# Weight chunks in two blocks of 4 KiB rows instead of one block of 8 KiB rows

### What does this kernel compute?

```python
D_MODEL = 2048
D_FF = (8 * D_MODEL // 3 + 127) // 128 * 128      # 5504

def conv_ffn(u, buf, w_up, conv_w, conv_b, w_down):
    S = u.shape[1]
    g, a = jnp.split(u @ w_up, 2, axis=-1)
    ext = jnp.concatenate([buf.astype(g.dtype), g], axis=1)
    gc = conv_b + sum(conv_w[j] * ext[:, j:j + S] for j in range(CONV_WIDTH))
    h = jax.nn.silu(gc) * a
    return h @ w_down, ext[:, -CONV_PAD:]

# trunk
for layer in range(DEPTH):
    u = rms_norm(x, norm_mix[layer])
    if layer % 2 == 0:
        y, (C, n, m) = mlstm_mixer(u, w_mlstm_in[j], ...)
    else:
        y, pbuf = pool_mixer(u, st_pool[j], pos0, w_pool[j], pool_scale[j])
    x = x + y
    u = rms_norm(x, norm_ffn[layer])
    y, cbuf = conv_ffn(u, st_conv[layer], w_up[layer], conv_w[layer], conv_b[layer], w_down[layer])
    x = x + y
out = rms_norm(x, norm_final)
```

### What was edited?

The tensor `weights` is laid out anew by the host, ahead of the launch: of each chunk, the left halves of all 128 rows come first (512 KiB), the right halves after them. A load of a chunk is still one transfer of 1 MiB into the same slot, in which partition p gets row p of both blocks, one behind the other. The last chunk, which was loaded by two transfers of half a row each, is loaded by two transfers of one block each. The mLSTM chunks and the tails stay as they were.

```diff
-              pool_keep=[PADW - NS, D], mix=[FFN0, P, CHUNK], weights=[N_CHUNKS - FFN0 - 2 * N_TAIL, P, CHUNK], tails=[2 * N_TAIL, P, 4 * TAIL])
+              pool_keep=[PADW - NS, D], mix=[FFN0, P, CHUNK], weights=[N_CHUNKS - FFN0 - 2 * N_TAIL, 2, P, FOLD], tails=[2 * N_TAIL, P, 4 * TAIL])
...
                 name, at, n = chunk_source(c)
                 if c == N_CHUNKS - 1:
 
-                    sp.dma_start(slots[slot][:, 0:FOLD], I[name][at][:, 0:FOLD]).then_inc(landed[slot], 16)
-                    sp.dma_start(slots[slot][:, FOLD:], I[name][at][:, FOLD:]).then_inc(final_landed, 16)
+                    sp.dma_start(slots[slot][:, 0:FOLD], I[name][at][0]).then_inc(landed[slot], 16)
+                    sp.dma_start(slots[slot][:, FOLD:], I[name][at][1]).then_inc(final_landed, 16)
+                elif name == "weights":
+                    sp.dma_start(slots[slot].rearrange("p (s n) -> p s n", s=2),
+                                 I[name][at].rearrange("s p n -> p s n")).then_inc(landed[slot], 16)
                 elif c == 0:
                     sp.dma_start(slots[slot][:, FOLD:], I[name][at][:, FOLD:]).then_inc(landed[slot], 16)
                 else:
...
     weights, tails = stream(a["w_pool"][0], a["w_up"], a["w_down"])
+    halves_apart = np.ascontiguousarray(weights.reshape(-1, P, 2, FOLD).transpose(0, 2, 1, 3))
```

More of the change, by code:

```diff
@@ L1484 @@
             "in_gains": gains, "in_bands": k["bands"], "in_pool_old": folded(a["state_pool"][0, c]).reshape(2, PADW, FOLD),
-            "in_pool_keep": np.ascontiguousarray(a["state_pool"][0, c, NS:]), "in_mix": mix_stream(a["w_mlstm_in"][0], a["w_mlstm_out"][0], c), "in_weights": weights, "in_tails": tails})
+            "in_pool_keep": np.ascontiguousarray(a["state_pool"][0, c, NS:]), "in_mix": mix_stream(a["w_mlstm_in"][0], a["w_mlstm_out"][0], c), "in_weights": halves_apart, "in_tails": tails})
     nc = bacc.Bacc("TRN2", target_bir_lowering=False, num_devices=CORES)
```

### What did one profiled run look like?

The page is one execution under the profiler, slowest core; times in us unless marked ns, Lnnn a source line. Parts: engine busy times, 40 slices in busy tenths (PEclk is TensorE's granted clock), DMA queues, the critical chain, the costliest instruction groups (busy, mean ns, idle before and its releaser), DMA issues.

```text
span 1122.1 us, 8970 instructions; the slowest of 8 cores (1117.7 to 1122.1 us)
## 1 busy us (share of the span) xinstructions
PE 798.5 (71%) x3782; PEld 315.2 (28%) x3782; DVE 141.1 (13%) x473; ACT 128.7 (11%) x261; POOL 16.0 (1%) x66
## 2 busy tenths in 40 slices
PE   2289999999993666767656666676666666666665
PEld 2287767423320111212212121321111111221211
DVE  0133431001110101102110000300010102100000
ACT  1162301002000110111110000101010101110000
POOL 0000000000010000000000000000000000000000
PEclk6589999999996999999999999899999999999999
DMA  2886999599999999999999999999999999999997
GB/s 70 221 268 222 333 337 332 202 314 340 345 339 171 337 336 345 345 330 347 341 315 345 338 338 343 340 336 343 343 338 338 342 334 342 341 331 336 342 342 245
DMA packets 50128, 351.94 MB, mean 314 GB/s; under 512 B 5776, under 2 KB 5984, under 8 KB 9896
## 3 DMA queue, kind: packets, MB, share of 16 engines
q1 hardware_dynamic: 49352, 348.36, 93.3%
q0 software_dynamic: 736, 3.01, 1.1%
HBM read 348.09 MB, written 3.31 MB: 313 GB/s over the span
## 4 chain that ended last, share of the span: by engine, by line
DMA 70%; PE 28%; DVE 1%; SPq 1%; ACT 0%; issue 0%; DVEq 0%
DMA ring<-in_weights 44%; DMA late_slot<-in_weights 17%; PE bank L385 15%; DMA ring<-in_tails 5%; DMA x_all<-in_x_all 4%; PE bank L568 3%; PE bank L642 2%; PE bank L643 2%; PE bank L644 2%; PE bank L583 2%; PE bank L681 1%; SPq L326 1%; PE bank L509 0%; PE bank L451 0%; PE bank L774 0%
## 5 line engine op out<-in xcount | busy, mean ns | idle before, releaser
L385 PE MATMUL bank<-ring,uT 128*64 128x512 f32 (+1 forms) x1432 | 342.4, 605 | 143.2 <-DMA ring<-in_weights 128.6
L385 PE MATMUL bank<-ring,hT 128*64 128x512 f32 x568 | 140.0, 613 | 79.8 <-DMA ring<-in_weights 79.8
L385 PEld LDWEIGHTS bank<-ring,uT 128*64 128x64 f32 x1432 | 91.7, 138 | 370.1 <-DMA ring<-in_weights 209.3
L385 PEld LDWEIGHTS bank<-ring,hT 128*64 128x64 f32 x568 | 41.5, 138 | 176.5 <-issue 175.9
L385 PE MATMUL bank<-late_slot,uT 128*64 128x512 f32 (+1 forms) x280 | 66.6, 596 | 28.8 <-DMA late_slot<-in_weights 26.1
L1237 DVE COPY gate_ext<-par_b 128x8 f32<-128x8 f32 (+1 forms) x22 | 3.7, 169 | 418.5 <-PE bank L692 374.8
L953 ACT ACTIVATE tapped<-gate_ext,par_b 128x66 f32<-128x66 f32 x86 | 31.0, 431 | 188.6 <-DVE gate_ext L1239 188.6
L946 ACT ACTIVATE gate_tok<-bank,stat 128x512 f32<-128x512 f32 (+1 forms) x22 | 13.8, 674 | 249.3 <-PE bank L385 249.3
L1244 DVE SCALAR_TENSOR_TENSOR tapped<-gate_ext,par_b,tapped 128x66 f32<-128x66 f32 x172 | 37.9, 282 | 33.3 <-ACT tapped L953 32.6
L642 PE MATMUL bank<-u_high,w_high 128*128 128x282 f32 x128 | 39.2, 307 | 0.0
L385 PE MATMUL bank<-late_slot,hT 128*64 128x512 f32 x120 | 29.1, 602 | 14.2 <-DMA late_slot<-in_weights 14.2
(11 more groups left out here) (220 smaller groups left out, 421.9 us busy)
## 6 DMA issues: line engine op xcount, KB each, us to landing
ring<-in_weights SPq DMA_DIRECT2D x203, 1024.0 KB, 31.9
ring<-in_mix SPq DMA_DIRECT2D x49, 1024.0 KB, 12.3
late_slot<-in_weights SPq DMA_DIRECT2D x46, 1024.0 KB, 31.8
ring<-in_tails SPq DMA_DIRECT2D x14, 768.0 KB, 28.4
early_slot<-in_mix SPq DMA_DIRECT2D x9, 1024.0 KB, 8.5
late_slot<-in_mix SPq DMA_DIRECT2D x4, 1024.0 KB, 8.7
x_all<-in_x_all SPq DMA_DIRECT2D x4, 564.0 KB
c_state<-in_state_c SPq DMA_DIRECT2D x1, 2048.0 KB, 16.5
```

What stands on the lines that cost most here:

```text
L385: m = pe.matmul(out[TW * j:TW * j + TW, 0:rhs[j].shape[-1]], lhs[j], rhs[j], start=first, stop=last)
```

### How fast was the old version?

| what | value |
|---|---|
| time, median of 3 (lowest, highest) | 1154.47 us (1154.29, 1156.41) |
| span of the profiled execution, slowest core | 1122.1 us |
| spans of the 8 cores | 1117.7 to 1122.1 us |
| PE (TensorE matmul) busy | 798.5 us, 71% of the span |
| DVE, ACT, POOL busy | 13%, 11%, 1% |
| moved by DMA | 351.94 MB, mean 314 GB/s |
| share of the busiest DMA queue | 93.3% |

### Did it help?

Change in run time: +1.2%.

The changed kernel takes 1172.80 us (median; 1167.45 to 1177.38), the kernel before beside it 1155.44 us (1154.29 to 1157.22). The ratio of the two is 1.0122, with a 95% interval of 1.0094 to 1.0150: the change makes the kernel slower, by about 14 us by this ratio and 17 us by the medians. The ratios in this document are taken from the executions in which neither half of the chip ran long at a lower granted clock, so they can differ a little from the quotient of the medians.

The account below looks back on a forecast made before the run. The prediction took the kernel to be bound by the stream of weights, where the change acts. Its only term, +0.25% of rate or -2 us, with nothing for further rows, led to 1152.5 us, range 1136 to 1167.

Parts of the forecast that it names:

- What bounds the kernel: Weight loads: their stream sets the time; 262 MB at 339 GB/s is 773 us, so 1% of rate is worth 7.7 us.
- The pace goes by bytes.: Weight stream: row length doesn't change the rate; 6 KiB tails move at 337 GB/s against 339 for 8 KiB rows.
- the term for the rows: Weight loads: the effect of row length on the rate, for which the forecast added no time.
- The rival: Weight loads: fixed 8 ns per row, 2000 more rows per engine, +16 us, 1171 us; slower outcomes together had 0.28.
- The place in memory: Weight loads: placement shifts the rate by a fraction of a per cent; shorter, more evenly spread rows give +0.25%, -2 us.

### Why was the prediction wrong?

The main cause of the outcome is the length of the rows: each row costs a DMA engine 9 ns beside its bytes, and the change doubles their number. In the traces a row of 8 KiB takes 309 ns when nothing delays it and a row of 4 KiB 159 ns, so two of them take 318 ns. The DMA engines are busy all the time in both kernels, and the MLP and pooling stages wait mainly for them. With 4 KiB rows the window 700 to 1080 us shows 329 GB/s instead of 339, with 2 KiB rows 313 to 316, and the times are 1155, 1173 and 1210 us.

- **What bounds the kernel.** The prediction said that the stream of weights sets the time and that 1% of its rate is worth 7.7 us. Held in kind: the stretch from the first load of MLP weights to the final store grew from about 848 to about 867 us. The rate fell by 2.9%, for which that price gives 23 us; the stretch grew by about 20 and the time by 14 to 17. The beginning of the stretch can be part of the difference, as TensorE is busy there without a gap too (in the kernel before up to about 330 us) and doesn't wait for the loads; no run shows how much.
- **"The pace goes by bytes."** This is the step that failed. It compared the tails, whose rows are 6 KiB, with the 8 KiB chunks, found 337 against 339 GB/s, and took the difference for nothing because 18.69 us of one trace can be off by half a microsecond. That the sample could not show an effect was taken as a sign that there was none, and the term for the rows was put at nothing. It measured 9 ns for each further row, 18 us in all. Loading rows of 4 KiB that lie next to each other in memory, 256 bytes apart, cost 1.7% on one chip (334 against 340 GB/s for whole rows) and 1.3% on another. The trace that the prediction was made from had the answer in its single rows: 309 ns for 8 KiB and 234 ns for the 6 KiB of the tails leave 75 ns for 2 KiB and 9 ns for the row itself, without the half microsecond of doubt.
- **The rival.** The prediction named a fixed cost per row, and drew a line through the two rates: 8 ns per row, +16 us, 1171 us. Single rows have 9 ns. The rates of whole windows scatter around it: 16 x 8192 / 329 - 16 x 8192 / 339 = 398.4 - 386.6 = 11.8 ns for the one row that is added to each 8 KiB, 9 ns for each of the next two, and 6.9 ns on the chip with 340 and 334 GB/s. (The prediction counted the rows of 250 chunks, and 249 changed theirs, as the last one had been loaded in halves before.) The time was 1172.8 us, outside the range that the prediction gave, whose upper end of 1167 us cut off this very case. The rival had the mechanism and nearly the size, and deserved more than the 28% that all slower outcomes got. That its line through two rates came so close is in part luck, as the half microsecond of doubt was as large as the whole term.
- **The place in memory.** The prediction expected that shorter, more evenly spread rows would help a little (+0.25% of rate). No run shows such a gain. With rows of 8 KiB read from two places 512 KiB apart the kernel took 1144.09 us beside 1143.45, and 4 KiB rows far apart and next to each other took 1170.70 and 1170.17 us on one chip, with the same 330 GB/s.
- **The queue.** The prediction didn't speak of it. The trace after shows loads landing 23.1 us after their issue instead of 31.9, and SyncE held for 2 to 4 us in each issue, which invites the reading that the queue starves. It doesn't: 8 KiB rows with at most seven loads under way ran at the full 341 GB/s, and the changed kernel with at most six, each issued in 0.37 us, stayed at 334 GB/s, the rate of 4 KiB rows on that chip with held issues.

What a DMA engine does in the 9 ns, no run here shows. The Trainium skill, "DMA: Bandwidth & Descriptors", section "Why small descriptors are slow (HBM only)", names about 3 cycles of an internal bus per packet beside one beat for 32 bytes, and 32 bytes of descriptor metadata for each operation. At the 850 MHz of its section "Where 436 GB/s comes from" that is, as an estimate, 75.3 ns for 2048 bytes and 3.5 ns a row, or 4.7 ns with one more beat for the metadata. The traces agree in the beats (75 ns) and in that the overhead comes again with each row, but they have 9 ns for it, about twice as much, and it was felt at rows of 2 to 8 KiB, where the example of the page has 256 bytes.

### What carries over to other kernels?

Where DMA engines are busy all the time and set the pace, keep the contiguous rows of a load as long as they can be: here each further row cost an engine 9 ns, which is 0.07 us for a load of 1 MiB with 8 further rows per engine, and 18 us for 32,000 rows over 16 engines in a stream that nothing hides. When the step in question rests on a few tenths of a per cent, a short stretch of one trace can't exclude it; look at the times of single rows of two sizes, or give the range room for it. And before two spans are compared, compare the granted clock in a stage that the change doesn't touch.

### What was not expected of the hardware?

- A fixed cost per row was visible at rows as long as 4 and 8 KiB: 9 ns beside 75 ns for each 2 KiB. The busy share of the DMA engines was the same 1.00 at 339 and at 329 GB/s: the share tells that they are occupied, not that they deliver.
- With 4 KiB rows, each issue of a 1 MiB load held SyncE for 2 to 4 us once the queue was long, and loads landed sooner after their issue (23.1 us, with 2 KiB rows 17.7 us, with 8 KiB rows 31.9 us). The time to landing says nothing of the rate: it was 23.1 us at 329 GB/s, and 21.4 us at 341 GB/s where at most seven loads of 8 KiB rows were under way.
- Chips differ: with 8 KiB rows 338 to 339 GB/s in the first profile and 340 to 341 on another chip, with 4 KiB rows 333 to 334 on that chip and 328 to 330 elsewhere. The kernel before took 1143 us on that chip and 1154 to 1156 us elsewhere.
- In the mLSTM stage, where TensorE is busy almost without a gap, the granted clock from 100 to 200 us was 1.00 on some cores and 0.78 to 0.92 on others with the same code, even within one execution; a core with the lower one ended about 24 us later. In the first profile all eight cores had 1.00 there.
